# A hybrid recurrent decoder layer on eight cores: weights laid out on the host as 128 long float32 rows per ring piece

## The edit

All weights are rearranged by numpy on the host, outside the timed kernel, still in float32. `wx` holds the 8 branch pieces and `wy` the 26 dense pieces, each as 128 rows of up to 4096 floats, in the order in which the ring slot holds them. A cast that read 1024 rows of 2 KB now reads 128 rows of 16 KB; one of the first 8 dense pieces, which was four transfers of 3072 rows of 512 B in all, is one transfer of 128 rows of 12 KB. Which bytes arrive in SBUF and in `wbf`, on which queue, in which order and behind which waits is as it was.

```diff
--- before.py
+++ after.py
@@ -45,6 +45,34 @@
 XSLOTS, YSLOTS = 2, 4
 
 ROUNDED_BEHIND = {(0, 5): 6, (0, NX): 10, (1, 5): 6, (1, 7): 4}
+
+
+X_COLS = ((512, 512), (0, 512), (1536, 512), (1024, 512), (3584, 256), (2560, 512), (3072, 512), (2048, 512))
+
+
+def _lay_out_weights(w_in, w_a_out, w_b_out, w_out, w_up, w_down):
+
+    tiled = lambda w, rows, cols: w[rows, cols].reshape(-1, 128, cols.stop - cols.start).transpose(1, 0, 2).reshape(128, -1)
+    every = slice(None)
+    wx = np.zeros((NX, 128, 4096), np.float32)
+    for p, (c, w) in enumerate(X_COLS):
+        wx[p, :, 0:8 * w] = tiled(w_in, every, slice(c, c + w))
+    wy = np.zeros((NY, 128, 4096), np.float32)
+    for p in range(8):
+        c = slice(p * 128, p * 128 + 128)
+        wy[p, :, 0:1024] = tiled(w_in, every, slice(3840 + p * 128, 3968 + p * 128))
+        wy[p, :, 1024:2048] = tiled(w_in, every, slice(4864 + p * 128, 4992 + p * 128))
+        wy[p, :, 2048:2560] = tiled(w_a_out, every, c)
+        wy[p, :, 2560:3072] = tiled(w_b_out, every, c)
+    for half in range(2):
+        wy[8 + half] = tiled(w_out, every, slice(half * 512, half * 512 + 512))
+    for q in range(2):
+        for r in range(4):
+            wy[10 + 8 * q + r] = tiled(w_up, every, slice(q * 2048 + r * 512, q * 2048 + r * 512 + 512))
+        for r in range(4):
+            half, kk = divmod(r, 2)
+            wy[14 + 8 * q + r] = tiled(w_down, slice((q * 16 + kk * 8) * 128, (q * 16 + kk * 8 + 8) * 128), slice(half * 512, half * 512 + 512))
+    return wx, wy
 
 
 def _build_consts():
@@ -183,8 +211,7 @@
     dout = lambda n, s: nc.dram_tensor(n, s, F32, kind="ExternalOutput").ap()
     xp = din("xp", [SEQ, D]); xs = din("xs", [64, D]); shs = din("shs", [NSB, D])
     shg = din("shg", [NSB, 4, 128, 128]); swk = din("swk", [NSB, 8, 64, 64])
-    w_in = din("w_in", [D, 5888]); w_a_out = din("w_a_out", [512, D]); w_b_out = din("w_b_out", [512, D])
-    w_out = din("w_out", [D, D]); w_up = din("w_up", [D, 4096]); w_down = din("w_down", [4096, D])
+    wx = din("wx", [NX, 128, 4096]); wy = din("wy", [NY, 128, 4096])
     wlora_d = din("wlora", [128, 512]); wgu_d = din("wgu", [128, 512])
     pv_d = din("pv", [128, NPV]); pb_d = din("pb", [128, NPB])
     cst_d = din("cst", [128, NCST]); cstf_d = din("cstf", [128, NCSTF])
@@ -196,9 +223,6 @@
     wbf = nc.dram_tensor("wbf", [NY, 128, 4096], BF16, kind="Internal").ap()
 
     wbfx = nc.dram_tensor("wbfx", [NX, 128, 4096], BF16, kind="Internal").ap()
-
-    rows_of = lambda w: w.rearrange("(kt p) c -> p kt c", p=128)
-    w_in_v, w_up_v, w_dn_v, w_ao_v, w_bo_v, w_o_v = (rows_of(w) for w in (w_in, w_up, w_down, w_a_out, w_b_out, w_out))
 
     with contextlib.ExitStack() as st:
         sb = lambda n, s, d: st.enter_context(nc.sbuf_tensor("sb_" + n, s, d))
@@ -366,8 +390,6 @@
                 e.wait_ge(*on("o_wkp"))
 
 
-        X_COLS = ((512, 512), (0, 512), (1536, 512), (1024, 512), (3584, 256), (2560, 512), (3072, 512), (2048, 512))
-
         def x_done(b, p):
 
             last = len(GR[b].tiles) - 1
@@ -385,22 +407,6 @@
             if r < 4:
                 return "up_mm", b, 16 * q + 4 * r + 3
             return "dn_mm", b, q, (r - 4) // 2, nt - 1
-
-        def y_sources(p):
-
-            if p < 8:
-                c = slice(p * 128, p * 128 + 128)
-                return (0, 8, w_in_v[:, :, 3840 + p * 128:3968 + p * 128]), (1024, 8, w_in_v[:, :, 4864 + p * 128:4992 + p * 128]), \
-                    (2048, 4, w_ao_v[:, :, c]), (2560, 4, w_bo_v[:, :, c])
-            if p < 10:
-                return (0, 8, w_o_v[:, :, (p - 8) * 512:(p - 7) * 512]),
-            q, r = divmod(p - 10, 8)
-            if r < 4:
-                return (0, 8, w_up_v[:, :, q * 2048 + r * 512:q * 2048 + r * 512 + 512]),
-            half, kk = divmod(r - 4, 2)
-            return (0, 8, w_dn_v[:, q * 16 + kk * 8:q * 16 + kk * 8 + 8, half * 512:half * 512 + 512]),
-
-
 
         first = [*xring, *(ary[:, 2048 * i:2048 * i + 2048].bitcast(BF16) for i in range(4)), *yring[-2:]]
 
@@ -452,8 +458,8 @@
         def pool(e):
             e.dma_start(out=cst[:], in_=cst_d).then_inc(*land("cst"))
             for p in range(NX):
-                c, w = X_COLS[p]
-                e.dma_start(out=x_piece(0, p, w), in_=w_in_v[:, :, c:c + w]).then_inc(*land(f"first{p}", 0, p))
+                w = 8 * X_COLS[p][1]
+                e.dma_start(out=first[p][:, 0:w], in_=wx[p, :, 0:w]).then_inc(*land(f"first{p}", 0, p))
                 if p == 3:
                     e.dma_start(out=wlora[:], in_=wlora_d).then_inc(*land("wlora"))
                     e.dma_start(out=wgu[:], in_=wgu_d).then_inc(*land("wgu"))
@@ -494,12 +500,10 @@
                 e.wait_ge(*on(name))
 
         def pool_round(e, p):
-            parts = y_sources(p)
             if p >= 2:
                 e.wait_ge(*on(f"rounded{p % 2}", p - 2))
-            for i, (at, k, src) in enumerate(parts):
-                w = src.shape[2]
-                e.dma_start(out=wbf[p, :, at:at + k * w].rearrange("p (k c) -> p k c", k=k), in_=src).then_inc(*land(f"rounded{p % 2}", p, *([i] if i + 1 < len(parts) else [])))
+            w = 3072 if p < 8 else 4096
+            e.dma_start(out=wbf[p, :, 0:w], in_=wy[p, :, 0:w]).then_inc(*land(f"rounded{p % 2}", p))
 
         def pool_norm_in(e, g):
             e.wait_ge(*on("chain_pe.y", 8 * g.id - 1))
@@ -1725,8 +1729,8 @@
     pb[:, PB_GMLP:PB_GMLP + D] = f(norm_mlp_g)[0][None, :]
     pb[:, PB_GFIN:PB_GFIN + D] = f(norm_final_g)[None, :]
     wlora = np.concatenate([f(w_decay_up)[0], f(w_aaa_up)[0]], axis=0)
-    shared = {"w_in": f(w_in)[0], "w_a_out": f(w_a_out)[0], "w_b_out": f(w_b_out)[0], "w_out": f(w_out)[0],
-              "w_up": f(w_up)[0], "w_down": f(w_down)[0], "wlora": f(wlora), "wgu": f(w_gate_up)[0],
+    wx, wy = _lay_out_weights(f(w_in)[0], f(w_a_out)[0], f(w_b_out)[0], f(w_out)[0], f(w_up)[0], f(w_down)[0])
+    shared = {"wx": wx, "wy": wy, "wlora": f(wlora), "wgu": f(w_gate_up)[0],
               "pv": pv, "pb": pb, "cst": cst, "cstf": cstf, "csts": csts, "esel": esel}
     xpn, xsn = f(x_prompt), f(x_sample)
     shn, wkn, sfn = f(state_hgrn)[0], f(state_wkv)[0], f(state_shift)[0]
```

## The computation

```python
D_MODEL = 1024; A_HEADS = 4; B_HEADS = 8; D_FF = 4096     # IN_COLS = 5888

def _layer(x, h_prev, s_a, s_b, lb, ...):
    h = _rmsnorm(x, norm_mix_g)
    u = jnp.einsum('btd,dc->btc', h, w_in)
    u_a = u[..., :A_COLS]
    u_b = u[..., A_COLS:A_COLS + B_COLS]
    u_g = u[..., A_COLS + B_COLS:]
    u_b_prev = h_prev @ w_in[:, A_COLS:A_COLS + B_COLS]
    o_a, s_a_new = _hgrn2_branch(u_a, lb, hgrn_norm_w, s_a)      # chunkwise gated recurrence
    o_b, s_b_new = _rwkv7_branch(u_b, u_b_prev, s_b, ...)        # delta-rule state update
    y_a = o_a.astype(x.dtype) @ w_a_out
    y_b = o_b.astype(x.dtype) @ w_b_out
    gate_a = jax.nn.sigmoid(u_g[..., :D_MODEL])
    gate_b = jax.nn.sigmoid(u_g[..., D_MODEL:])
    x = x + (gate_a * y_a + gate_b * y_b) @ w_out
    h2 = _rmsnorm(x, norm_mlp_g)
    x = x + jnp.square(jax.nn.relu(h2 @ w_up)) @ w_down
    return x, h[:, -1, :], s_a_new, s_b_new
```

## Where the time went without the edit

| | |
|---|---|
| time, median of 3 runs | 1920.16 us (1917.02 to 1923.76) |
| profiled execution, slowest core | 1915.4 us |
| spans of the eight cores | 1892.1 to 1915.4 us |
| PE busy | 1498.4 us (78%) |
| DVE busy | 849.8 us (44%) |
| ACT busy | 736.9 us (38%) |
| DMA packets | 88837, of them 29680 under 512 B |
| q0 (GpSimd's queue, casts included) | 63056 packets, 71.80 MB, 23.7% of 16 engines |
| q1 (SyncE's queue) | 21024 packets, 138.12 MB, 21.6% |

### One profiled run, no edit

How to read it: one execution, slowest core, us unless ns; L and a number is a source line. 1 busy time by engine, 2 the same in 40 slices (tenths; PEclk the granted TensorE clock), 3 DMA queues, 4 the chain that set the end, 5 groups by cost and what they waited for, 6 DMA issues and landing times.

```text
span 1915.4 us, 33515 instructions; the slowest of 8 cores (1892.1 to 1915.4 us)
## 1 busy us (share of the span) xinstructions
PE 1498.4 (78%) x13424; PEld 732.3 (38%) x13424; DVE 849.8 (44%) x1517; ACT 736.9 (38%) x1344; POOL 98.3 (5%) x136
## 2 busy tenths in 40 slices
PE   4583467888888989888899888888997854789945
PEld 2322452443344424433445244334452322354432
DVE  1446233345834443457444434574444345434321
ACT  3553233355523343555233425552333233421221
POOL 3022001000000010000000100000000101000000
PEclk9685556997999989989999899889998876899967
DMA  9999957995312243313122424231222846113387
GB/s 213 187 150 130 105 68 143 170 203 97 125 55 90 75 181 114 139 67 110 68 90 78 178 97 143 72 110 68 90 79 87 254 165 192 55 57 132 121 274 254
DMA packets 88837, 243.52 MB, mean 127 GB/s; under 512 B 29680, under 2 KB 56688, under 8 KB 72560
## 3 DMA queue, kind: packets, MB, share of 16 engines
q0 software_dynamic: 63056, 71.80, 23.7%
q1 hardware_dynamic: 21024, 138.12, 21.6%
q10 hardware_dynamic: 4608, 31.46, 4.8%
HBM read 252.65 MB, written 48.44 MB: 157 GB/s over the span
## 4 chain that ended last, share of the span: by engine, by line
PE 59%; DVE 15%; DMA 9%; ACT 9%; issue 7%; POOL 0%; ACTq 0%; DVEq 0%; another core or an unknown queue 0%; SPq 0%; POOLq 0%
PE ps L1030 13%; PE ps L1018 10%; PE ps L986 8%; PE ps L707 4%; PE ps L594 4%; DMA sb_yring<-wbf 3%; DMA sb_ary<-w_in 2%; PE ps L997 2%; DMA sb_xring<-wbfx 2%; PE ps L795 1%; PE ps L686 1%; PE ps L783 1%; PE ps L675 1%; PE ps L871 1%; DVE sb_arx L1529 1%
## 5 line engine op out<-in xcount | busy, mean ns | idle before, releaser
L1018 PE MATMUL ps<-sb_hT,sb_yring 128*128 128x512 bf16 (+1 forms) x1280 | 275.2, 369 | 10.8 <-DMA sb_yring<-wbf 8.1
L1030 PE MATMUL ps<-sb_yring,sb_ary 128*128 128x512 bf16 (+1 forms) x1088 | 269.4, 396 | 10.7 <-DMA sb_yring<-wbf 5.9
L1655 DVE TENSOR_TENSOR sb_ary<-sb_ary 128x512 bf16<-128x512 f32 (+1 forms) x160 | 95.0, 595 | 160.9 <-ACT sb_ary L1335 160.0
L1018 PEld LDWEIGHTS ps<-sb_hT,sb_yring 128*128 128x128 bf16 x1280 | 109.3, 106 | 140.5 <-issue 51.0
L986 PE MATMUL ps<-sb_hT,sb_yring 128*128 128x512 bf16 (+1 forms) x640 | 139.5, 367 | 22.3 <-DMA sb_yring<-wbf 11.8
L1335 ACT ACTIVATE sb_ary<-ps 128x512 f32<-128x512 f32 (+1 forms) x160 | 83.2, 522 | 187.4 <-PE ps L1018 186.3
L1030 PEld LDWEIGHTS ps<-sb_yring,sb_ary 128*128 128x128 bf16 (+1 forms) x1088 | 103.2, 102 | 134.4 <-issue 36.9
L1630 DVE SCALAR_TENSOR_TENSOR sb_ary<-sb_ary,ps 128x512 f32<-128x512 f32 (+1 forms) x80 | 47.4, 594 | 223.3 <-PE ps L986 194.1
L1662 DVE TENSOR_TENSOR sb_ary<-sb_ary,ps 128x512 f32<-128x512 f32 (+1 forms) x68 | 46.7, 686 | 151.8 <-PE ps L1030 151.7
L707 PE MATMUL ps<-sb_hT,sb_xring 128*128 128x512 bf16 (+1 forms) x448 | 92.2, 363 | 19.0 <-DVE sb_arx L1459 10.2
L594 PE MATMUL ps<-sb_hT,sb_xring 128*128 128x512 bf16 (+1 forms) x448 | 90.8, 351 | 18.0 <-DMA sh_s<-sb_arx 7.2
(11 more groups left out here) (282 smaller groups left out, 2345.4 us busy)
## 6 DMA issues: line engine op xcount, KB each, us to landing
sb_yring<-wbf SPq DMA_DIRECT2D x90, 1024.0 KB, 6.0
sb_yring<-wbf SPq DMA_DIRECT2D x40, 768.0 KB, 6.4
sb_xring<-wbfx ACTq DMA_DIRECT2D x28, 1024.0 KB, 6.4
wbf<-w_up POOLq DMA_DIRECT2D x8, 1024.0 KB, 25.0
wbf<-w_down POOLq DMA_DIRECT2D x8, 1024.0 KB, 19.8
sb_ary<-xp POOLq DMA_DIRECT2D x16, 512.0 KB, 7.0
y_p<-sb_ary POOLq DMA_DIRECT2D x16, 512.0 KB, 5.1
sb_arx<-xp POOLq DMA_DIRECT2D x12, 512.0 KB, 5.8
```

The source lines that it names most:

```text
L1018: m = e.matmul(p, wu[:, k, (fb % 4) * 128:(fb % 4 + 1) * 128], h[:, k, 0:n], start=k == 0, stop=k == 7)
L1030: m = e.matmul(p, Y.aT[:, k, i * 128:i * 128 + r], wd[k // 8][:, k % 8, :], start=k == 0, stop=k == 15)
L1655: e.tensor_tensor(Y.aT[:, s % 16, 0:n], rl, rl, ALU.mult)._wait_ge(*on("rl", b, s)).then_inc(*inc("aT", b, s))
```

## Expected

TensorE's dense products were taken to bound the kernel over the whole span, with the change acting in block 0. The terms -25 - 3 + 5 = -23 us gave 1897 us, range 1868 to 1928.

## Measured

The edit cost 2.3% of the run time.

The change made the kernel slower: 1967.62 us (1959.94 to 2004.77, 4 runs) against 1918.59 us (1916.72 to 1923.76, 4 runs) for the kernel before on the same chips. The ratio is 1.0232, 95% interval 1.0192 to 1.0273. It lies outside the range that was forecast and on the other side.

The account below looks back on a forecast made before the run.

Parts of the forecast that it names:

- finish the casts of block 0 near 150 to 180 us: Block 0: with the new layout its casts are through near 150 to 180 us instead of 265.
- 25 us of issue gaps: TensorE's recurrence, 160 to 260 us: 37 us of issue fall to about 12, a gain of 25 us.
- 3 us gained by earlier dense pieces in block 1: Block 1: landing its dense pieces earlier gives about 3 us more.
- 5 us lost at the start: Start: constants and inputs share the engines with packets of 16 KB and come perhaps 5 us later.
- the packet was taken for the row: Casts of block 0: time reckoned by row, 16 KB for branch and later dense pieces, 12 KB for 8 dense pieces.
- the speed of the casts: Block 0: at q1's rate 16 KB take about 785 ns; successive groups of 8 pieces take 50, 38 and 50 us.
- The gaps of issue: Chain of 160 to 260 us, 37.4% issue: pieces up to 5.45 us read as instruction fetches queued behind the casts.
- case for a slower time (1938 us): Inputs of the start some 20 us late, fetches waiting behind 785 ns packets as before: 1938 us; slower given 0.19.

## Review

### Why the prediction was wrong

The prediction was 1897 us, a gain of 23 us, from three terms: fewer and longer cast packets finish the casts of block 0 near 150 to 180 us, which removes 25 us of issue gaps from TensorE's recurrence; 3 us gained by earlier dense pieces in block 1; 5 us lost at the start. The kernel took 1967.62 us against 1918.59, ratio 1.0232.

**The main cause.** The full dense pieces, cast from DRAM to DRAM, have rows of 4096 floats that touch each other in the source and in the destination, and the transfer joined four of them into one packet: 32 packets of 32 KB written (64 KB read), each holding its DMA engine for 4.6 us, in place of 1024 packets of 1 KB. When block 1 starts its dense part, its weight loads share the engines with the last ten casts. A load of a piece took a median of 44.6 us and not 17.2, TensorE waited 40.1 us for three of them, and the stretch of block 1 from its first gate product to its first output product took 119.5 us in place of 75.7. Behind each of the three waits TensorE also ran at half clock for a while (granted 0.50 to 0.55): the first eight gate products took about 3.6 us and not 1.9, some 5 us in all. The 44 us of this stretch account for the loss: its start was 9 us late, its end 52, and the end of the profiled executions 43. With only the dense pieces laid out anew the ratio was 1.0224. With the change as it is but 32 unread floats behind each row of 4096, which keeps the rows apart as packets of 8 KB written, the stretch fell to 81.7 us and the ratio to 1.0049. That isolates the joining: row length, number and order of transfers and bytes cast were all the same. Only the distance between rows grew too, from 16384 to 16512 bytes; between 200 and 240 us the casts wrote 6.9 bytes per ns and engine with and without the gap, so their rate did not change with it.

**How a long packet starves a load.** The first load of 768 KB behind the start of the gates is 128 packets, 8 for each engine. If an engine takes one packet of each queue in turn, the load waits for 8 casts of 4.63 us and moves 8 packets of its own of 0.48 us, together 41 us (an estimate from the packet records of 340 to 380 us); the chain of waits has it at 38.01 us. With the gap, 8 turns of 1.02 and 0.45 us make 11.8 us, and the shortest load there took 11.7 us; the median was 30.1 us, so the estimate holds for a load with nothing else in its way. The Trainium skill, "DMA: Bandwidth & Descriptors", section "Queues, rings and completion order", says that each DMA engine goes round robin between the queues and changes only at the end of a packet. This trace agrees: between the issue and the landing of the load of 38.01 us, 114 of the long cast packets started, about 7 for each engine, beside its own 8.

**First failed step: the packet was taken for the row.** The forecast reckoned with packets of 16 KB read for all pieces. It held for the branch pieces, which go to SBUF, and for the dense pieces with 3072 floats a row, which end in a gap. It failed for the 18 dense pieces whose rows touch on both sides. The packet counts show it: the gap brought the profile page's count from 39877 to 41605, and 1728 is 18 times 96.

**Second failed step: the speed of the casts.** The forecast took the rate of plain loads and gave a row of 16 KB 785 ns, so 6.3 us for a piece. The packets of the branch pieces were near that (a mean of 852 ns). But between 200 and 240 us, with hardly anything beside them, the DRAM-to-DRAM casts wrote at about the same rate whatever their packets from 1 KB up: mean 162 ns for 1 KB in the kernel before, 593 ns for 4 KB in a kernel with rows of 8 KB, 1188 ns for 8 KB with the gap, 4773 ns for 32 KB in the changed kernel, so 6.3 to 6.9 bytes per ns and engine. Only the packets of 256 bytes, from the rows of 512 B, were slower (mean 60 ns, 4.3 bytes per ns, between 100 and 160 us), and packets of 6144 bytes took their place with 7.4 bytes per ns. The issues of the casts show how little came of it: the six dense pieces from the third on went out one in 10.9 us before (115.2 to 180.5 us) and one in 10.3 us after (100.9 to 162.4 us), and the last eight of block 0 one in 10.4 us in both kernels. The last cast of block 0 was issued at 235.5 us and not at 253.1, mostly because the series started 14 us earlier, and the casts ended at 251 and not at 269 us, where the forecast had 150 to 180. So most of the room that the forecast wanted to free never came free.

**The gaps of issue were read rightly, but were not removed.** With ten of the casts moved from block 0 to block 1 in the kernel before, the share of issue in the chain of 180 to 260 us fell from 42.4% to 14.1%, the gates of block 1 started at 299.6 us and not 327.2, and the one run took 1896.87 us against 1914.98. The share of 42.4% of 80 us is 34 us and that of 14.1% is 11, so the term of 25 us was there to be had by moving the casts; about 18 us of it reached the end. The packet records bear out that the gaps are fetches: each of the seven pieces of issue over 2 us between 180 and 260 us before overlaps one 16 KB packet of the instruction queue, and with the casts moved such packets run beside no piece over 0.63 us. In the changed kernel the casts still filled that stretch: issue stayed at 36.6% of 160 to 260 us against 37.4%, in pieces of up to 9.35 us against 5.45. The Trainium skill, "Runtime: NRT & Kernel Launch", section "Instruction fetch mechanics", says that the instruction memory of an engine is refilled in blocks of 16 KiB by DMA; the trace has 112 packets and 1.84 MB on the instruction queue, 16.4 KB each. It calls the cost mostly hidden; beside casts that fill the engines the measured gaps were up to 9.35 us, and here the measurement decides.

**The start was nearly right at the end, by a path that was not foreseen.** The first product came 22 us late (50.8 against 29.0), as the constants and inputs waited behind casts of 8 KB written; the wait for the constants grew from 13.7 to 36.3 us. The forecast put 5 us. With only the branch pieces laid out anew the first product was as late, yet only about 5 us were left at the gates of block 1 (331.8 against 327.2), and the ratio was 1.0033, about 6 us. Part came back at once: the third branch piece had landed when it was wanted, so the products of the first three branch pieces ended 14 us late and not 22 (73.1 against 58.7). The rest came back before block 1. There too the last cast of block 0 was issued some 15 us earlier (238.6 and not 253.1 us); that this is the reason was not tested by itself.

**Third failed step: block 1's loads beside the casts had no term.** The forecast asked how early the pieces would be ready in `wbf` (a gain of 3 us), not how the loads from it would fare beside the casts; measured, that stretch lost 44 us. Its case for a slower time (1938 us) named late inputs and fetches, and not these loads.

### What to carry to other kernels

Before a layout is made contiguous, ask what the DMA will make one packet of: rows that touch in the source and in the destination can be joined, and packets of 32 KB on a background queue starved the weight loads beside them here. Keep a gap or a tiled order so that the background packets stay smaller than those of the loads: with rows of 2 and 8 KB the casts wrote 1 and 4 KB a packet beside loads of 6 and 8 KB, and nothing was lost. From packets of 1 KB up these casts moved their bytes at nearly one rate, so fewer packets did not shorten them. Moving them away from a stretch of many small instructions took 18 us off in one run, more than any layout here.

### What the runs showed of the hardware that was not expected

- A DRAM-to-DRAM cast of 128 touching rows of 16 KB went as 32 packets that write 32 KB each; with 128 bytes of gap in the source it went as 128 packets of 8 KB. A cast of such rows into SBUF kept 128 packets of 8 KB.
- The rate of these casts per engine hardly depends on the packet from 1 KB to 32 KB written: 6.3 to 6.9 bytes per ns between 200 and 240 us. With packets of 256 bytes it was 4.3 between 100 and 160 us.
- Beside casts that fill the DMA engines, the 16 KB packets of the instruction queue came with gaps of 2 to 9 us in which TensorE's chain waited for nothing the profile shows; with the casts moved away there was no such gap.
- The kernel hardly felt the packet size of the dense casts from 1 KB to 4 KB written (ratios 0.9982 and 0.9980 with rows of 2 KB and 8 KB), lost 0.5% at 8 KB with a late start included, and 2.3% at 32 KB.
